# First norm of the first sequence with five row buffers, and the value projection moved inside it

## The chip, the cores and the metric

One Trainium2 chip, eight cores, one program on all of them. Each core has a matrix engine (TensorE, PE in the profile; its weight loads are PEld), VectorE (DVE), ScalarE (ACT), GpSimd (POOL) and SyncE (SP), each with an instruction stream of its own, tied together by semaphores. SP and POOL issue the transfers (DMA), SP on queue q1 and POOL on queue q0. The metric is the device time of the slowest of the eight cores, in microseconds (us).

## The reference, cut to what matters

```
h = rms_norm(x, norm1_g) * (1 + scale1) + shift1      # x (16, 2048, 1024): 16 sequences of 2048 tokens
q, k, v, z, xbc, dt = split(h @ w_in)                 # q, k, v: 8 heads of 128 each
x = x + gate1 * (concat(rms(moba_attention(q, k, v)), rms(ssd(z, xbc, dt))) @ w_out)
h = rms_norm(x, norm2_g) * (1 + scale2) + shift2
x = x + gate2 * conv_ffn(h)
```

The shift, scale and gate of a sequence are rows of silu(c) @ w_ada + b_ada. Two sequences go to each core; no core needs another's data.

## The kernel before, in words

A core runs: the first pieces of the modulation (`pe_ada` and its like), the first norm of sequence 0 (`*_norm`), then for each sequence attention (`*_attn`), the SSD group (`*_ssd`) and a tail with output projection, second norm and feed-forward (`*_tail`). Sequence 1 gets its first norm inside the tail of sequence 0. Where one stage ends and the next overlaps it in memory, all engines meet: `meet` drains an engine and waits until all five have come.

Order generators (`norm_order`, `attn_order`, ...) are walked by every engine; each engine does its part of a unit and waits by semaphore. So an engine works strictly in the generator's order.

The first norm works on 16 token tiles ("rows") of 128 tokens. For each row: SP loads it (`sp_row`, 512 KB) into one of two buffers `rowd`; ACT squares and sums it into `nsq` (`act_row`, tile `nsink`); POOL makes 1/rms (two small operations, `nsq`, `nrs`) and the scaled row `xn` (`pool_row`; four buffers). A buffer is loaded anew when POOL has made `xn` from it. For each pair of rows (`("nt", ...)`) PE transposes 16 blocks of `xn` into four PSUM banks (`pe_nt`), and ACT and DVE drain two banks each into `hT`, with scale and shift (`act_nt`, `dve_nt`).

After the meeting attention begins with v: for each row two units of eight matmuls 128x512 (`("v", tt, 0)` drained by DVE, `("v", tt, 1)` by ACT) into `vtok`; then the q and k units of head 0 (`proj_units`), then the heads.

Transfers around this place. POOL issues `wa` (two pieces of w_ada, 2 MB each as they land), and, before its first row, `wv` and two `wqk`. After the meeting it fills a column of `vtok` with ones, then issues the next piece of w_ada, `wdt`, four `wx` and `wz` (`ada_piece_issue`, `pool_ssd_weights`). At the end of the q and k units of head 0 it issues `wqk` of head 2, scales `wofull` into `woscl` (`wout_scale`), and issues six casts of w_up and w_down from DRAM to DRAM; eight score tiles later, at the unit `gate2`, it waits for the next `wofull` and scales that. SP, after the meeting, loads `wofull`, stores `woscl` and so on, one block after the other (`sp_attn`).

The SBUF map gives `vtok` and `grow` the bytes of `rowa`, `rowb`, `rowd` and `xn` in turn, so v can't be written while rows are in use.

Of the kernel before, what the change touches and what calls it, by code (L numbers as in the profile page):

```python
# [8 lines left out]
BF16 = mybir.dt.bfloat16  # L9
AF = mybir.ActivationFunctionType  # L10
# [4 lines left out]
NSEQ = 2  # L15
# [180 lines left out]

def attn_order(b):

    for tt in range(16):
        yield ("v", tt, 0)  # L200
        yield ("v", tt, 1)
    yield from proj_units(0)
    late, n = [], 0
    for h in range(8):
        side = proj_units(h + 1) if h + 1 < 8 else []
        units, taken = len(side), 0
        n0 = n
        for j in range(4):
            segs = segments(j)
            for si, seg in enumerate(segs):  # L210
                for kt in seg:
                    yield ("s1", h, j, kt)
                    n += 1
                    while late and late[0][0] <= n:
                        yield late.pop(0)[1]
                    if n == n0 + 8:
                        yield ("gate2", h)
                    while side and taken * 30 < (n - n0) * units:
                        yield side.pop(0)
                        taken += 1  # L220
                late.append((n + 2, ("pv", h, j, si)))
            late += [(n + 3, ("fin", h, j)), (n + 6, ("yt", h, j))]
            late.sort(key=lambda d: d[0])
        yield from side
        if h == 7:
            yield from (d[1] for d in late)
        if b == 0:
            yield ("ada", h)
# [79 lines left out]


def norm_order(b):  # L310
    for tt in range(16):
        yield ("row", 0, b, tt)
        if tt % 2:
            yield ("nt", 0, b, tt // 2)


def tail_order(b, more):
# [34 lines left out]
def build(nseq=NSEQ):  # L352
# [5 lines left out]
    x_d = dram("x", [NSEQ, S, D])  # L358
# [62 lines left out]
    hT = base.put("hT", [128, 8, S], BF16)  # L421

    sh = Shelf(base.at, END)
# [7 lines left out]
    sh = Shelf(mix.at, END - 32768)  # L431
# [7 lines left out]
    rowd = sh.ring("rowd", 2, [128, 1024])  # L439
    xn = sh.ring("xn", 4, [128, 1024])  # L440
    nsink = sh.put("nsink", [128, 1024], BF16)
    fhalo = sh.put("fhalo", [128, NJ, 2, 2])
    fcorr = sh.put("fcorr", [128, NJ, 2, 2])
    fcor1 = sh.put("fcor1", [128, NJ, 2, 1])
# [24 lines left out]
    wv = Shelf(wup_at, END).put("wv", [128, 8, 1024], BF16)  # L469
    wq = Shelf(agv_at, END).ring("wqk", 2, [128, 8, 2, 128], BF16)  # L470
    sh = Shelf(agv_at + 8192, w_at)
    vtok = sh.put("vtok", [128, 16, 8, 129], BF16)
    wa2 = sh.ring("wa2", 1, [128, 8, 512], BF16)
    grow = sh.put("grow", [NSEQ, 512])
    qf = sh.ring("qf", 3, [128, 512])
    lnv = sh.put("lnv", [128, 512])
    rs = sh.put("rs", [128, 512])
# [9 lines left out]
    kmf = sh.put("kmf", [128, 8])  # L487
    kmb = sh.put("kmb", [128, 8], BF16)
    wofull = sh.put("wofull", [128, 1024])
    woscl = sh.put("woscl", [128, 1024], BF16)  # L490
    NPT = 10
    sh = Shelf(wup_at, wup_at + 16384)
    PT = sh.ring("PT", NPT, [128, 512], BF16)
# [113 lines left out]
    def pe_nt(e, w, b, p, ring):  # L607
        for kk in range(4):
# [6 lines left out]
                             xn[p % 2 * 2 + i][:, k * 128:(k + 1) * 128], ident_f[:])  # L615
            t.then_inc(*u.filled)

    def pe_norm(e, b):
        e.wait_ge(*consts.at("all"))
        for s in norm_order(b):  # L620
            if s[0] == "nt":
                pe_nt(e, *s[1:], "T4")

    def pe_proj(e, u, w, g):
        e.wait_ge(*u.empty)
# [4 lines left out]
    def pe_attn(e, b):  # L630
        n, slot = 0, {}
        for s in attn_order(b):
            kind, h = s[0], s[1]
            hb = h % 2
            if kind == "v":
                tt, hf = s[1:]
                u = PS.take("A", "v", b, tt, hf)
                e.wait_ge(*u.empty)
                e.wait_ge(*d_wv[0].at(b))
                for k in range(8):  # L640
                    i = e.mm(u.t[:], hT[:, k, tt * 128:(tt + 1) * 128], wv[:, k, hf * 512:(hf + 1) * 512], k == 0, k == 7)
                i.then_inc(*u.filled)
            elif kind == "qk1":
                ti, g = s[2:]
                u = PS.take("A", "qk1", b, h, ti, g)
# [211 lines left out]
    def act_ada(e):  # L857
# [2 lines left out]
        e.wait_ge(*d_const[2].at())  # L860
        e.act(cT[:], cT[:], AF.Silu).then_inc(*act_prep.tick("c"))

    def row_source(e, w, b, tt):
        if w:
            e.wait_ge(*x1_set.at(b, tt, 1))
            return rowa[tt % 3]
        e.wait_ge(*d_rowd[tt % 2].at(b, tt))
        return rowd[tt % 2]

    def act_row(e, w, b, tt):  # L870
        src = row_source(e, w, b, tt)
# [8 lines left out]
    def act_nt(e, w, b, p):  # L880
        scl, sh_ = ((scl1, 0), (scl2, 3))[w]
        for kk in (0, 2):
# [6 lines left out]
                          scale=scl[:, k, b:b + 1], bias=modT[:, sh_, k, b:b + 1])  # L889
            i.then_inc(*u.drained)  # L890

    def act_norm(e, b):
        e.wait_ge(*consts.at("all"))
        for s in norm_order(b):
            (act_row if s[0] == "row" else act_nt)(e, *s[1:])

    def act_attn(e, b):
        n, used = 0, []
        for s in attn_order(b):
            kind, h = s[0], s[1]  # L900
            if kind == "v" and s[2] == 1:
                tt = s[1]
                u = PS.of("v", b, tt, 1)
                e.wait_ge(*u.full)
                e.act(vtok[:, tt, 4:8, 0:128], u.t[:].rearrange("p (a b) -> p a b", b=128), AF.Copy).then_inc(*u.drained)
            elif kind == "qk2":
                ti, g = s[2:]
                u = PS.of("qk2", b, h, ti, g)
                e.wait_ge(*u.full)
                p = h * 8 + ti * 4 + g - 1  # L910
                if p >= 0:
                    e.wait_ge(*q_rs.at(b, p // 8, p // 4 % 2, p % 4))
                e.act(lnv[:], u.t[:], AF.Ln, scale=1.0 / 128, bias=epsT[:, 0:1]).then_inc(*u.drained)
                e.wait_ge(*u.out)
                if p >= 0:
                    e.wait_ge(*qk_done.at(b, p // 8, p // 4 % 2, p % 4))
                e.act(rs[:], lnv[:], AF.Exp, scale=-0.5).then_inc(*q_rs.tick(b, h, ti, g))
            elif kind == "s1":
                j, kt = s[2:]
                c0 = max(0, kt - 4 * j) * 128  # L920
                u = PS.of("s1", b, h, j, kt)
                e.wait_ge(*u.full)
                if n >= NPT:
                    e.wait_ge(*used[n - NPT].full)
                e.act(PT[n % NPT][:, c0:512], u.t[:, c0:512], AF.Exp, scale=128 ** -0.5).then_inc(*u.drained)
                si = 0 if j < 2 else kt // 2
                used.append(PS.of("pv", b, h, j, si, 1))
                n += 1
            elif kind == "fin":
                j = s[2]  # L930
                e.wait_ge(*rcp_set.at(b, h, j))
                if h or j:
                    e.wait_ge(*y_ssq.at(b, h if j else h - 1, (j - 1) % 4))
                for q in range(4):
                    i = e.act(junk4[:, q, :], acc[j % 2][:, q, 0:128], AF.Square, scale=rcp[j % 2][:, q:q + 1],
                              accum_out=ssqh[:, 4 * j + q, h:h + 1])
                i.then_inc(*y_ssq.tick(b, h, j))
            elif kind == "yt":
                j = s[2]
                u = PS.of("yt", b, h, j)  # L940
                e.wait_ge(*u.full)
                e.act(yaT[:, h, j * 512:(j + 1) * 512], u.tb[:, 0:512], AF.Copy).then_inc(*u.drained)
# [186 lines left out]
    def dve_nt(e, w, b, p):  # L1129
        scl, sh_ = ((scl1, 0), (scl2, 3))[w]  # L1130
        for kk in (1, 3):
# [6 lines left out]
                         scl[:, k, b:b + 1], modT[:, sh_, k, b:b + 1], ALU.mult, ALU.add)  # L1138
            i.then_inc(*u.drained)

    def dve_norm(e, b):
        for s in norm_order(b):
            if s[0] == "nt":
                dve_nt(e, *s[1:])

    def dve_attn(e, b):
        for s in attn_order(b):
            kind, h = s[0], s[1]
            hb = h % 2
            if kind == "v" and s[2] == 0:  # L1150
                tt = s[1]
                u = PS.of("v", b, tt, 0)
                e.wait_ge(*u.full)
                e.copy(vtok[:, tt, 0:4, 0:128], u.t[:].rearrange("p (a b) -> p a b", b=128)).then_inc(*u.drained)
            elif kind == "qk1":
                ti, g = s[2:]
                u = PS.of("qk1", b, h, ti, g)
# [277 lines left out]
    def pool_row(e, w, b, tt):  # L1435
        q, r_ = nsq[w][:, tt % 4:tt % 4 + 1], nrs[w][:, tt % 4:tt % 4 + 1]
        e.wait_ge(*n_sq.at(w, b, tt))
        e.ts(q, q, 1.0 / D, EPS, ALU.mult, ALU.add).then_inc(*n_var.tick(w, b, tt))
        e.wait_ge(*n_var.at(w, b, tt))
        if tt >= 4:  # L1440
            e.wait_ge(*n_xn.at(w, b, tt - 4))
        e.tt(r_, q, halfT[:], ALU.pow).then_inc(*n_rs.tick(w, b, tt))
        e.wait_ge(*n_rs.at(w, b, tt))
        p = xn_before(w, b, tt // 2)
        if p:
            e.wait_ge(*PS.of("nt", *p, 3).full)
        e.ts(xn[tt // 2 % 2 * 2 + tt % 2][:], (rowa[tt % 3] if w else rowd[tt % 2])[:], r_, None, ALU.mult).then_inc(
            *n_xn.tick(w, b, tt))

    def pool_norm(e, b):  # L1450
        for s in norm_order(b):
            if s[0] == "row":
                pool_row(e, *s[1:])
# [18 lines left out]

    def pool_attn(e, b, zero):
        n = 0
        e.memset(vtok[:, :, :, 128], 1.0).then_inc(*zeroed.tick("vone", b))
        if b == 0:
            ada_piece_issue(e, 0)
        pool_ssd_weights(e, b)
# [158 lines left out]
            e.dma(t, src).then_inc(*d_const[i].tick())  # L1637

    def sp_row(e, b, tt):
        if tt >= 2:  # L1640
            e.wait_ge(*n_xn.at(0, b, tt - 2))
        elif b:
            e.wait_ge(*gate_ok.at(b - 1, tt))
        e.dma(rowd[tt % 2][:], x_d[b, tt * 128:(tt + 1) * 128, :]).then_inc(*d_rowd[tt % 2].tick(b, tt))

    def sp_norm(e, b):
        for s in norm_order(b):
# [245 lines left out]
```

## Time and profile before

| | us |
|---|---|
| runs shown (3): median, lowest to highest | 3371.59, 3105.73 to 3407.24 |
| the profiled execution's own time | 3105.13 |
| its span, slowest core (core 4) | 3103.6 |
| spans of the eight cores | 3081.7 to 3103.6 |

| engine | busy us | share of the span |
|---|---|---|
| PE | 2586.5 | 83% |
| DVE | 1967.0 | 63% |
| ACT | 1621.1 | 52% |
| POOL | 1349.6 | 43% |

Shares over the whole span are an average over stages with different limits. The chain that ended last is 50% PE, 15% ACT, 14% DVE, 13% "issue" (the engine waited for nothing that the profile shows) and 4% DMA. The change touches only the first 200 us or so; the views below are of that stretch of core 4, and of one place in the tail.

### The profile page before, as it was taken

The numbers are of one execution on the slowest core, as the hardware profiler recorded it, in microseconds if no ns is written. First come the engines' busy times: TensorE is split into PE (matmuls) and PEld (weight loads), VectorE is DVE, ScalarE is ACT, GpSimd is POOL, SyncE is SP. The second block draws the span as 40 slices with busy tenths as digits, with TensorE's granted clock in tenths as the row PEclk, the third lists the DMA queues.
The fourth block names the chain that finished last, engine by engine and source line by source line (L and its number), as shares of the span: only waits on it lengthen the run. The fifth ranks groups of instructions, "written<-read, shape, count | busy, mean of one in ns | idle before, by whom it ended". The sixth has DMA issues, their size and how long they took to land.

```text
span 3103.6 us, 55103 instructions; the slowest of 8 cores (3081.7 to 3103.6 us)
## 1 busy us (share of the span) xinstructions
PE 2586.5 (83%) x14797; PEld 1354.2 (44%) x15072; DVE 1967.0 (63%) x3842; ACT 1621.1 (52%) x3396; POOL 1349.6 (43%) x2618
## 2 busy tenths in 40 slices
PE   1677778768887999999999778776888889999999
PEld 1334444435554444444444344443555534444444
DVE  0236666666774569877751666665766645987784
ACT  2336677656655345544421677775565633544441
POOL 4223343236645566655211322223554455755511
PEclk9799999889999999999999998988998999999999
DMA  8546768332313455444442000003222153644342
GB/s 152 112 57 94 107 104 110 67 48 35 42 28 92 146 174 180 163 156 146 141 123 48 15 15 8 8 1 55 35 39 31 29 182 111 234 132 140 133 143 82
DMA packets 86571, 288.54 MB, mean 93 GB/s; under 512 B 10168, under 2 KB 18488, under 8 KB 83776
## 3 DMA queue, kind: packets, MB, share of 16 engines
q0 software_dynamic: 55872, 175.73, 26.9%
q1 hardware_dynamic: 30400, 109.27, 10.7%
q8 instruction: 133, 2.18, 0.3%
q14 instruction: 166, 1.36, 0.2%
HBM read 319.09 MB, written 55.07 MB: 121 GB/s over the span
## 4 chain that ended last, share of the span: by engine, by line
PE 50%; ACT 15%; DVE 14%; issue 13%; DMA 4%; POOL 3%; ACTq 1%; DVEq 1%; SPq 0%; POOLq 0%; another core or an unknown queue 0%
PE ps L115 47%; DVE xT L136 3%; DVE ag L136 2%; PE ps L118 2%; ACT junk L121 2%; ACT PT L121 2%; ACT lnv L121 2%; DMA rowd<-x 2%; DVE av L136 1%; ACT rs L121 1%; DVE rowb L124 1%; ACT xT L121 1%; DVE bcf L136 1%; DMA rowd<-bgate 1%; DVE qf L140 1%
## 5 line engine op out<-in xcount | busy, mean ns | idle before, releaser
L115 PE MATMUL ps<-hT,wup 128*128 128x512 bf16 x2757 | 620.1, 380 | 19.0 <-DVE ag L136 14.9
L115 PEld LDWEIGHTS ps<-hT,wup 128*128 128x128 bf16 x2816 | 273.5, 98 | 356.8 <-issue 37.8
L121 ACT ACTIVATE PT<-ps 128x512 bf16<-128x512 f32 (+3 forms) x640 | 307.1, 525 | 158.4 <-PE ps L115 133.7
L115 PE MATMUL ps<-wdn,actT 128*128 128x512 bf16 x1379 | 310.2, 379 | 2.0 <-DVE actT L124 0.4
L124 POOL TENSOR_TENSOR sq<-qf 128x512 bf16<-128x512 f32 x128 | 145.8, 1139 | 355.5 <-DVE qf L140 355.0
L136 DVE SCALAR_TENSOR_TENSOR ag<-ps,pfm_sb,ag 128x511 f32<-128x511 f32 x352 | 263.4, 748 | 40.7 <-ACT ag L121 7.2
L136 DVE SCALAR_TENSOR_TENSOR av<-ps,pfm_sb,av 128x511 f32<-128x511 f32 x352 | 263.3, 748 | 33.1 <-DVE av L124 0.9
L124 POOL TENSOR_TENSOR rowa<-rowa,rowb 128x512 f32<-128x512 f32 x128 | 162.3, 1268 | 236.9 <-DVE rowb L124 235.0
L115 PE MATMUL ps<-hT,wqk 128*128 128x512 bf16 x985 | 253.2, 400 | 8.1 <-ACT lnv L121 2.7
L121 ACT ACTIVATE ag<-ag 128x512 f32<-128x512 f32 x176 | 110.9, 630 | 255.6 <-DVE ag L136 255.6
L115 PE MATMUL ps<-qT,kT 128*128 128x512 bf16 (+3 forms) x600 | 193.2, 360 | 55.9 <-ACT PT L121 21.7
L115 PE MATMUL ps<-vtok,PT 128*128 128x129 bf16 x2176 | 203.2, 235 | 43.0 <-POOL PT L155 30.7
L115 PEld LDWEIGHTS ps<-wdn,actT 128*128 128x128 bf16 x1408 | 137.7, 98 | 166.6 <-issue 0.9
L115 PEld LDWEIGHTS ps<-vtok,PT 128*128 128x128 bf16 x2176 | 154.8, 105 | 109.6 <-issue 90.9
L155 POOL TENSOR_SCALAR_AFFINE_SELECT PT<-PT 128x128 bf16<-128x128 bf16 x256 | 83.4, 334 | 265.8 <-ACT PT L121 261.9
L115 PE MATMUL ps<-hT,wx 128*128 128x512 bf16 x746 | 185.6, 393 | 8.5 <-DVE xT L136 6.4
L136 DVE SCALAR_TENSOR_TENSOR xT<-ps,pfm_sb,xT 128x511 f32<-128x511 f32 (+2 forms) x192 | 143.7, 749 | 51.7 <-ACT xT L121 33.0
L133 POOL TENSOR_SCALAR fcorr<-fhalo,pfm_sb 128x2 f32<-128x2 f32 x264 | 120.0, 454 | 119.5 <-DVE av L136 69.4
L159 POOL DMA_DIRECT2D wup<-w_up_bf x176 | 103.8, 590 | 144.8 <-PE ps L115 107.5
L136 DVE SCALAR_TENSOR_TENSOR acc<-ps,msk,acc 128x129 f32<-128x129 f32 x576 | 158.7, 343 | 3.9 <-PE ps L115 3.0
L121 ACT ACTIVATE ag<-ps,pfm_sb 128x512 f32<-128x512 f32 x176 | 135.9, 772 | 45.8 <-PE ps L115 45.4
L115 PEld LDWEIGHTS ps<-hT,wqk 128*128 128x128 bf16 x1024 | 100.3, 101 | 121.5 <-issue 30.5
(189 smaller groups left out, 5088.0 us busy)
## 6 DMA issues: line engine op xcount, KB each, us to landing
wup<-w_up_bf POOLq DMA_DIRECT2D x176, 512.0 KB, 4.3
wx<-w_xbc POOLq DMA_DIRECT2D x96, 256.0 KB, 3.9
rowd<-x SPq DMA_DIRECT2D x32, 512.0 KB, 3.7
rowa<-x SPq DMA_DIRECT2D x32, 512.0 KB, 3.6
x_scr<-rowa SPq DMA_DIRECT2D x32, 512.0 KB, 2.6
rowa<-x_scr SPq DMA_DIRECT2D x32, 512.0 KB, 4.9
y<-rowa SPq DMA_DIRECT2D x32, 512.0 KB, 2.7
w_up_bf<-w_up POOLq DMA_DIRECT2D x22, 512.0 KB, 17.8
```

Source lines behind the costliest of these rows:

```text
L115: return NO_INST if self.h is None else self.h.matmul(out, lhsT=lhsT, rhs=rhs, start=start, stop=stop)
L118: return NO_INST if self.h is None else self.h.transpose(out=out, in_=in_, identity=ident)
L121: return NO_INST if self.h is None else self.h.activation(out=out, in_=in_, func=func, **kw)
L124: return NO_INST if self.h is None else self.h.tensor_tensor(out=out, in0=in0, in1=in1, op=op)
L133: return self.h.tensor_scalar(out=out, in0=in0, scalar1=s1, scalar2=s2, op0=op0, op1=op1)
L136: return NO_INST if self.h is None else self.h.scalar_tensor_tensor(out=out, in0=in0, scalar=scalar, in1=in1, op0=op0, op1=op1)
L140: return NO_INST if self.h is None else self.h.tensor_copy(out=out, in_=in_)
L155: return NO_INST if self.h is None else self.h.affine_select(out=out, in_=in_, pattern=pattern, compare_op=op, fill=fill, base=base, chann ...
L159: return NO_INST if self.h is None else self.h.dma_start(out=out, in_=in_)
```

## The change

`norm_order` now loads and squares rows two pairs ahead of their transposes, and puts the four v units of a pair behind the transposes of the next pair. `attn_order` has the v units only for sequence 1. In the first norm of sequence 0 rows use five buffers (the two `rowd` and the three `rowa`). `vtok`, `woscl` and `grow` move to bytes behind `xn`. The ones column of `vtok` is written ahead of the rows for sequence 0. The code of the v units moves into `pe_v`, `act_v` and `dve_v`, unchanged.

```diff
 def attn_order(b):
-    for tt in range(16):
-        yield ("v", tt, 0)
-        yield ("v", tt, 1)
+    if b:
+        for tt in range(16):
+            yield ("v", tt, 0)
+            yield ("v", tt, 1)
     yield from proj_units(0)
...
 def norm_order(b):
-    for tt in range(16):
-        yield ("row", 0, b, tt)
-        if tt % 2:
-            yield ("nt", 0, b, tt // 2)
+    rows = [[("row", 0, b, 2 * p), ("row", 0, b, 2 * p + 1)] for p in range(8)] + [[], [], []]
+    yield from rows[0] + rows[1]
+    for p in range(9):
+        if p < 8:
+            yield ("nt", 0, b, p)
+        yield from rows[p + 2]
+        if p:
+            for tt in (2 * p - 2, 2 * p - 1):
+                yield ("v", tt, 0)
+                yield ("v", tt, 1)
...
     sh = Shelf(agv_at + 8192, w_at)
-    vtok = sh.put("vtok", [128, 16, 8, 129], BF16)
     wa2 = sh.ring("wa2", 1, [128, 8, 512], BF16)
-    grow = sh.put("grow", [NSEQ, 512])
...
+    sh = Shelf(xn_end, w_at)
+    vtok = sh.put("vtok", [128, 16, 8, 129], BF16)
     woscl = sh.put("woscl", [128, 1024], BF16)
+    grow = sh.put("grow", [NSEQ, 512])
...
+    def pe_v(e, b, tt, hf):
+        u = PS.take("A", "v", b, tt, hf)
+        e.wait_ge(*u.empty)
+        e.wait_ge(*d_wv[0].at(b))
+        for kk in (2, 3):
+            e.wait_ge(*PS.of("nt", 0, b, tt // 2, kk).out)
+        for k in range(8):
+            i = e.mm(u.t[:], hT[:, k, tt * 128:(tt + 1) * 128], wv[:, k, hf * 512:(hf + 1) * 512], k == 0, k == 7)
+        i.then_inc(*u.filled)
...
+    def row_buf(w, b, tt):
+        return rowa[tt % 3] if w else rowd[tt % 2] if b else (rowd + rowa)[tt % 5]
...
     def pool_norm(e, b):
+        e.memset(vtok[:, :, :, 128], 1.0).then_inc(*zeroed.tick("vone", b))
...
     def pool_attn(e, b, zero):
         n = 0
-        e.memset(vtok[:, :, :, 128], 1.0).then_inc(*zeroed.tick("vone", b))
+        if b:
+            e.memset(vtok[:, :, :, 128], 1.0).then_inc(*zeroed.tick("vone", b))
...
     def sp_row(e, b, tt):
-        if tt >= 2:
-            e.wait_ge(*n_xn.at(0, b, tt - 2))
+        k = 2 if b else 5
+        if tt >= k:
+            e.wait_ge(*n_xn.at(0, b, tt - k))
         elif b:
             e.wait_ge(*gate_ok.at(b - 1, tt))
-        e.dma(rowd[tt % 2][:], x_d[b, tt * 128:(tt + 1) * 128, :]).then_inc(*d_rowd[tt % 2].tick(b, tt))
+        e.dma(row_buf(0, b, tt)[:], x_d[b, tt * 128:(tt + 1) * 128, :]).then_inc(*row_load(b, tt).tick("row", b, tt))
```

How the order of instructions moves, PE first, in the first norm from the end of the second pair's transposes on (`ident_f,xn` are transposes, `wv,hT` the v matmuls):

```order
 L118 MATMUL ps<-ident_f,xn_92 128x128 x2
 L118 MATMUL ps<-ident_f,xn_93 128x128 x2
+L115 MATMUL ps<-wv,hT 128x512 x32
 L118 MATMUL ps<-ident_f,xn_90 128x128 x2
 L118 MATMUL ps<-ident_f,xn_91 128x128 x2
```

32 v matmuls (one pair's) now stand between the transposes of two pairs; this comes six times. Behind the last pair's transposes PE has this:

```order
 L118 MATMUL ps<-ident_f,xn_92 128x128 x2
 L118 MATMUL ps<-ident_f,xn_93 128x128 x2
-L115 MATMUL ps<-wv,hT 128x512 x256
+L115 MATMUL ps<-wv,hT 128x512 x64
 L115 MATMUL ps<-hT,wqk_137 128x512 x24
```

Of 256 v matmuls in one run, 64 are left there, and the meeting now stands between them and the `wqk` matmuls instead of ahead of them. On ACT, at the start of the first norm (`nsink` is the square of a row, `hT` the drain of a transposed pair; in brackets the semaphores waited for):

```order
 L121 ACTIVATE nsink,nsq_66<-rowd_88 128x1024 [waits consts,d_rowd0]
 L121 ACTIVATE nsink,nsq_66<-rowd_89 128x1024 [waits d_rowd1,n_sq]
+L121 ACTIVATE nsink,nsq_66<-rowa_83 128x1024 [waits d_rowa0,n_sq]
+L121 ACTIVATE nsink,nsq_66<-rowa_84 128x1024 [waits d_rowa1,n_sq]
 L121 ACTIVATE hT<-ps,modT,s_59 128x256 [waits dve_prep,bank_full4]
```

The squares of rows 2 and 3 now stand ahead of the drains of the first pair. On POOL, at the end of the first norm:

```order
-L133 TENSOR_SCALAR xn_93<-rowd_89,nrs_68 128x1024 [waits n_rs]
-L152 MEMSET vtok 128x128 [waits phase_done]
-L159 DMA wa_140<-w_ada 128x8x512
+L133 TENSOR_SCALAR xn_93<-rowd_88,nrs_68 128x1024 [waits n_rs]
+L159 DMA wa_139<-w_ada 128x8x512 [waits phase_done]
 L159 DMA wdt<-w_dt 128x128
 L159 DMA wx_127<-w_xbc 128x1024
```

The memset has left its place at the meeting; the weight transfers still come behind the meeting (`phase_done`), which itself now comes behind v.

## Rows read from the trace of the kernel before

**Rows 1.** Chain that ended last, first 350 us: start us, length us, what.

```profile
2.91 47.22 DMA rowd<-x
...
63.27 2.38 PE ps L118 x10
...
110.47 2.38 PE ps L118 x10
...
124.76 10.74 PE ps L115 x49
```

**Rows 2.** Timeline, one pair of rows: start us, us, engine, instruction, [idle before <-releaser].

```profile
35.91 1.06 ACT L121 ACTIVATE nsink<-rowd 128x1024 bf16<-128x1024 f32 x1 [12.16 <-DMA rowd<-x]
...
50.27 1.06 ACT L121 ACTIVATE nsink<-rowd 128x1024 bf16<-128x1024 f32 x1 [13.21 <-DMA rowd<-x]
...
54.66 1.02 ACT L121 ACTIVATE hT<-ps,modT,s 128x256 bf16<-128x256 f32 x2 [3.24 <-PE ps L118]
...
59.25 1.06 ACT L121 ACTIVATE nsink<-rowd 128x1024 bf16<-128x1024 f32 x1 [0.83 <-DMA rowd<-x]
...
62.01 1.12 POOL L133 TENSOR_SCALAR xn<-rowd,nrs 128x1024 f32<-128x1024 f32 x1 [0.17 <-POOL nrs L124]
...
63.27 3.22 PE L118 MATMUL ps<-ident_f,xn 128*128 128x128 f32 x14 [1.60 <-POOL xn L133]
```

**Rows 3.** Timeline of PE, 178 to 240 us: head 0's projections and first scores.

```profile
179.80 5.34 PE L115 MATMUL ps<-hT,wqk 128*128 128x512 bf16 x24
...
202.96 3.07 PE L115 MATMUL ps<-hT,wqk 128*128 128x512 bf16 x8
```

**Rows 4.** Timeline of PE in the tail, transposes between matmuls.

```profile
1030.32 1.89 PE L115 MATMUL ps<-wout,hT 128*128 128x512 bf16 x8
1032.05 1.91 PE L118 MATMUL ps<-ident_f,xn 128*128 128x128 f32 x16
1033.79 1.89 PE L115 MATMUL ps<-wout,yaT 128*128 128x512 bf16 x7
```

**Rows 5.** Windows: start:end us, length, engines' busy us, granted clock, DMA share, GB/s.

```profile
100.00:110.00 10.00, 3.88 (x16) 3.13 (x16) 1.99 (x4) 4.22 (x8) 4.27 (x7) 0.50 0.38 110
140.00:150.00 10.00, 9.95 (x47) 4.51 (x46) 2.08 (x3) 1.80 (x3) 0.00 (x0) 1.00 1.11 162
1030.00:1035.00 5.00, 5.00 (x33) 3.25 (x31) 2.49 (x3) 2.30 (x4) 2.41 (x5) 1.00 0.28 108
```

**Rows 6.** Tile vtok: instructions with ns min/median/max, first and last start us.

```profile
L140 DVE CAST vtok<-ps x16: 693/694/695, 126.5 to 178.3; 128x512 bf16<-128x512 f32 x16
L121 ACT ACTIVATE vtok<-ps x16: 599/599/601, 128.3 to 180.1; 128x512 bf16<-128x512 f32 x16
```

**Rows 7.** Timeline, the meeting: DVE's last drain ahead of it.

```profile
123.25 1.00 DVE L133 TENSOR_SCALAR hT<-ps,s,modT 128x256 bf16<-128x256 f32 x2 [0.71 <-PE ps L118]
```

**Rows 8.** Timeline of POOL, 100 to 260 us.

```profile
124.90 0.96 POOL L159 DMA_DIRECT2D wa<-w_ada  x1
...
128.50 0.57 POOL L159 DMA_DIRECT2D wz<-w_z  x1
182.64 1.04 POOL L124 TENSOR_TENSOR sq<-qf 128x512 bf16<-128x512 f32 x1 [53.58 <-DVE qf L140]
...
229.55 1.11 POOL L133 TENSOR_SCALAR woscl<-wofull,pfm_sb 128x1024 bf16<-128x1024 f32 x1 [13.13 <-DMA wofull<-w_out]
```

**Rows 9.** Timeline of POOL behind that, the next scale of wofull.

```profile
250.65 1.13 POOL L133 TENSOR_SCALAR woscl<-wofull,pfm_sb 128x1024 bf16<-128x1024 f32 x1
```

**Rows 10.** DMA issues, 119 to 165 us: count, KB each, us from issue to landing.

```profile
wz<-w_z POOLq DMA_DIRECT2D x1, 2048.0 KB, 31.5
```

**Rows 11.** DMA issues, 198 to 212 us, same columns.

```profile
wofull<-w_out SPq DMA_DIRECT2D x1, 512.0 KB, 28.6
w_out_bf<-woscl SPq DMA_DIRECT2D x1, 256.0 KB, 14.1
```

**Rows 12.** Page, part 6: rows of x over the whole span, same columns.

```profile
rowd<-x SPq DMA_DIRECT2D x32, 512.0 KB, 3.7
```

More of the change, by code:

```diff
@@ L441, in build @@
     nsink = sh.put("nsink", [128, 1024], BF16)
+    xn_end = sh.at
     fhalo = sh.put("fhalo", [128, NJ, 2, 2])
@@ L489, in build @@
     wofull = sh.put("wofull", [128, 1024])
+    assert sh.at <= xn_end
+    sh = Shelf(xn_end, w_at)
+    vtok = sh.put("vtok", [128, 16, 8, 129], BF16)
     woscl = sh.put("woscl", [128, 1024], BF16)
+    grow = sh.put("grow", [NSEQ, 512])
     NPT = 10
@@ L622, in pe_norm @@
                 pe_nt(e, *s[1:], "T4")
+            elif s[0] == "v":
+                pe_v(e, b, *s[1:])
     def pe_proj(e, u, w, g):
@@ L635, in pe_attn @@
             if kind == "v":
[L636 to L642, printed above, removed]
+                pe_v(e, b, *s[1:])
             elif kind == "qk1":
@@ L861, in act_ada, with row_load @@
         e.act(cT[:], cT[:], AF.Silu).then_inc(*act_prep.tick("c"))
+    def row_buf(w, b, tt):
+        return rowa[tt % 3] if w else rowd[tt % 2] if b else (rowd + rowa)[tt % 5]
+    def row_load(b, tt):
+        return d_rowd[tt % 2] if b else (d_rowd + d_rowa)[tt % 5]
     def row_source(e, w, b, tt):
@@ L866, in row_source @@
             return rowa[tt % 3]
-        e.wait_ge(*d_rowd[tt % 2].at(b, tt))
-        return rowd[tt % 2]
+        e.wait_ge(*row_load(b, tt).at("row", b, tt))
+        return row_buf(w, b, tt)
     def act_row(e, w, b, tt):
@@ L890, in act_nt, with act_v @@
             i.then_inc(*u.drained)
+    def act_v(e, b, tt, hf):
+        if hf == 1:
+            u = PS.of("v", b, tt, 1)
+            e.wait_ge(*u.full)
+            e.act(vtok[:, tt, 4:8, 0:128], u.t[:].rearrange("p (a b) -> p a b", b=128), AF.Copy).then_inc(*u.drained)
     def act_norm(e, b):
@@ L894, in act_norm @@
         for s in norm_order(b):
-            (act_row if s[0] == "row" else act_nt)(e, *s[1:])
+            if s[0] == "v":
+                act_v(e, b, *s[1:])
+            else:
+                (act_row if s[0] == "row" else act_nt)(e, *s[1:])
     def act_attn(e, b):
@@ L900, in act_attn @@
             kind, h = s[0], s[1]
[L901 to L905, printed above, removed]
+            if kind == "v":
+                act_v(e, b, *s[1:])
             elif kind == "qk2":
@@ L1139, in dve_nt, with dve_v @@
             i.then_inc(*u.drained)
+    def dve_v(e, b, tt, hf):
+        if hf == 0:
+            u = PS.of("v", b, tt, 0)
+            e.wait_ge(*u.full)
+            e.copy(vtok[:, tt, 0:4, 0:128], u.t[:].rearrange("p (a b) -> p a b", b=128)).then_inc(*u.drained)
     def dve_norm(e, b):
@@ L1144, in dve_norm @@
                 dve_nt(e, *s[1:])
+            elif s[0] == "v":
+                dve_v(e, b, *s[1:])
     def dve_attn(e, b):
@@ L1149, in dve_attn @@
             hb = h % 2
[L1150 to L1154, printed above, removed]
+            if kind == "v":
+                dve_v(e, b, *s[1:])
             elif kind == "qk1":
@@ L1446, in pool_row @@
             e.wait_ge(*PS.of("nt", *p, 3).full)
-        e.ts(xn[tt // 2 % 2 * 2 + tt % 2][:], (rowa[tt % 3] if w else rowd[tt % 2])[:], r_, None, ALU.mult).then_inc(
+        e.ts(xn[tt // 2 % 2 * 2 + tt % 2][:], row_buf(w, b, tt)[:], r_, None, ALU.mult).then_inc(
             *n_xn.tick(w, b, tt))
     def pool_norm(e, b):
+        e.memset(vtok[:, :, :, 128], 1.0).then_inc(*zeroed.tick("vone", b))
         for s in norm_order(b):
```

## The prediction

> **What bounds the kernel now.** I read the chain of waits over the first 350 us first, since the change touches only the time until head 0 begins. There the chain goes through three stretches [rows 1]. Until about 50 us it is the transfer of the first rows of x: row 0 is squared at 35.91 and row 1 only at 50.27, both times with ACT idle for a transfer [rows 2]. Then come the pairs of the first norm; the transposes of pair 1 end the chain at 63.27 and those of pair 6 at 110.47, so a pair takes 47.20 / 5 = 9.44 us. Then, from 124.76, the chain is PE alone: 256 v matmuls until the first `wqk` matmul at 179.80 [rows 3], 55.04 us, 0.215 us each, 6.88 us for the 32 of a pair.
>
> The windows say what is idle in which stretch [rows 5]. In 10 us of the first norm PE is busy 3.88, ACT 4.22, POOL 4.27, DVE 1.99 and the DMA engines 0.38 of the time: nothing is full, a row simply goes round (load, square, scale, transpose, drain) with two buffers. In 10 us of v PE is busy 9.95 and ACT and DVE about 2. So the first norm has a free PE and v has free everything else; each could cover the other.
>
> **The change, part by part.** I call the time of the first `wqk` matmul M; before, M = 179.80. What comes ahead of it is worked out first, then what the shift does to what follows.
>
> *Where PE's unbroken work can begin.* Rows 0 and 1 stand first in SP's queue as before, so they land as before. Row 3 is squared at 59.25, straight behind its landing [rows 2]. With five buffers it is asked for at once, but it stands behind rows 0 to 2 and the weights in the same 16 engines, so I take no gain. ACT now squares rows 2 and 3 ahead of the drains of pair 0: these move from 54.66 to about 60.5 (59.25 + 1.06 and a short read of the sum), and with twice 1.02 end near 62.5. DVE's two drains don't move. Row 3 is scaled until 62.01 + 1.12 = 63.13, as before, so the transposes of pair 1 run at 63.27 to 66.49 as before: the later drains cost nothing, because row 3's scaling ends after them. If they were late, each us would cost one.
>
> *From there to the end of v.* PE has eight blocks of v (8 x 6.88 = 55.0) and the transposes of pairs 2 to 7. Their price: 14 took 3.22 in the first norm, so 16 take 3.68 [rows 2]; in the tail, between matmuls, 16 take 1033.79 - 1032.05 = 1.74 [rows 4]. These are the bounds; I take 1.74, as the new place, with 32 matmuls on either side, is most like the tail: 6 x 1.74 = 10.4. The clock read 0.50 (of two levels, 1.2 and 2.4 GHz) late in the first norm and 1.00 in the tail's row and in v [rows 5]. The first matmuls behind a slow stretch cost more: eight took 3.07 at 202.96 [rows 3] where eight take 1.89 [rows 4]; I add this 1.2 once. End of v: 66.5 + 55.0 + 10.4 + 1.2 = 133.1.
>
> The Trainium skill speaks against this price. Its page "TensorE: Matmul & The Clock Gate", section "Part 4: PE-mode transpose", says that for transposes "HAM K=8/8 doesn't engage", that is, the full clock. This trace agrees for the first norm alone (0.50) and not for the tail's mixture (1.00); by the page the clock would fall in each pair, which is the first rival below.
>
> *Could another engine set the pair's time?* A pair costs PE 6.88 + 1.74 = 8.6. ACT: two squares 2 x 1.06 and their short reads, two drains 2 x 1.02, two copies of v 2 x 0.60 [rows 6], under 6. DVE: drains about 2.0 and copies 2 x 0.69, 3.4. POOL as before about 4. DMA 3.8 of 10. All are below 8.6. The scaling of a pair has the whole period of the pair ahead of it to finish in, and a row's load that of two and a half pairs. So I cost rows, squares and drains behind pair 1 at nothing: PE's v work covers them.
>
> *The meeting.* It moves behind v. Before, PE went from v to `wqk` without a gap; now the last copy of v must end first. The last one began at 180.1, 0.3 behind the last matmul, and takes 0.60 [rows 6]; from DVE's last drain (123.25 + 1.00) to the first matmul behind the meeting at 124.76 it was 0.5 [rows 1, 7]. M = 133.1 + 0.3 + 0.6 + 0.5 = 134.5, and the gain until there is 179.8 - 134.5 = 45.3.
>
> *POOL behind the meeting.* The memset goes to where POOL waits for row 0 (free). But seven issues, 124.90 to 129.07 [rows 8], were covered by v and now stand ahead of POOL's first square of q. That began 182.64 - 179.80 = 2.8 behind M; the issues now end about 3.7 behind it. The square takes 1.04, so it is done at M + 4.8, and PE comes for it only when its 24 matmuls are through, 5.3 behind M [rows 3]. Covered, narrowly; without that cover it would be 1 us.
>
> *The transfers behind the meeting.* Those seven ran from 124.90 until `wz` landed at 128.50 + 31.5 = 160.0 [rows 8, 10], 35 us under v. They now run from M to M + 35, into the end of head 0's projections. The place where this can hurt is POOL's wait for the second `wofull`: it ended at 229.55, M + 49.8, after 13.1 us of idling [rows 8], and POOL's masks for head 0, and so PE, stand behind it. That `wofull` is issued behind a store; the store took 14.1 and the load landed 28.6 after its issue [rows 11], both beside full POOL queues, and row 1 took 50.27 - 35.91 = 14.4 beside the weight loads [rows 2]. Three transfers of SP, beside different traffic and of two sizes, took about 14 each: what they wait for is that POOL's queue is not empty, not how much is in it. So I take 0: the wait moves with M. Bounds: if `wofull` had to wait for all that POOL queued, 35 + 28.6 = 63.6, it would land 14 later; if one of the two transfers met an empty queue, 14 earlier. The third `wofull`: its scale stood at 250.65 [rows 9], M + 70.9; POOL's queue is now empty at about M + 63.6, and a store and a load at 3.7 each [rows 12] make M + 71. I cost it at nothing, but its cover is gone; at the loaded price (two times 14 from M + 51) it would be 8 late.
>
> *The sum.* 45.3 and nothing given back: 3105.13 - 45.3 = 3059.8, about **3060 us**. It is made against the profiled execution (span 3103.6). That agrees with the lowest of the runs shown, 3105.73; their median, 3371.59, is 8.6% above it, and none of these rows explains that, so the forecast is for an execution like the profiled one.
>
> **The rivals.**
>
> *The clock falls in each pair.* The transposes then cost 3.68 in all six pairs (6 x 1.94 = 11.6), and the first eight v matmuls of the seven later blocks 1.2 more each (8.4): 20 given back, 3080 us. For it: 0.50 in the first norm. Against it: 1.00 in the tail, where 16 transposes stand between runs of matmuls as they will here. This is the case of the page above.
>
> *POOL's backlog delays `wofull`.* It lands 14 later, head 0 waits so much longer: 3074. For it: 28.6 is long for 0.5 MB, and that was with less ahead of it. Against it: 14 for each of three unlike transfers.
>
> *Rows still set the pace, and v adds to it.* If the pairs kept 9.44 and v came on top, M = 66.5 + 6 x (9.44 + 6.88) + 2 x 6.88 + 1.4 = 179.6: no change, 3105. The change would not have done what it says. For it only that ACT and POOL work in strict order; against it the sums per engine.
>
> *Slower: PE stays at half clock through the whole stage.* Place: the pair loop. Price: v matmuls at twice 0.215, so 256 x 0.43 = 110.1, transposes 6 x 3.68 = 22.1; M = 66.5 + 110.1 + 22.1 + 1.4 = 200, 20 later than before: 3125. It turns to a loss once the mean v matmul costs over 0.351 (179.8 - 1.4 - 66.5 - 22.1 = 89.8 for 256), so with 63% of them at half clock. Against it: 1.00 throughout v and in the tail.
>
> **How the numbers follow.** Chances: the forecast 0.62; clock in each pair 0.15; backlog 0.14; rows' pace 0.03; half clock throughout 0.03; a larger gain, with the wait for `wofull` shortened by one transfer and no slow first matmuls (3060 - 15 = 3045 or less), 0.03. The range 3044 to 3088 takes in forecast, both middle rivals with room for a late third `wofull`, and leaves out about 0.15. Two per cent, about what a measurement of this kernel can tell from no change, is 62 us: more than the stage can give even if all goes well: PE's own eight blocks of each kind (69 us) can't start before row 1 is squared at 50.27, so M stays above 121 and the gain below 59. So faster by over 2% has 0.05, slower 0.03 (none of the rivals reaches it), within 2% 0.92.
>
> **What would show it.** In the profile after: transposes of pair 1 at about 63, then blocks of v with 16 transposes between them, 8.6 us apart, PE busy over 9.5 in 10 us and clock 1.00; the first `wqk` matmul near 134.5; the chain through PE there, not through `nsink` or `xn`. A period of 10 to 12 with transposes at 3.7 is the first rival, 16 the third. POOL's second scale of `wofull` should stand 50 behind the first `wqk`; 60 and more is the backlog. What would make it wrong without a rival of mine: rows 2 and 3 landing later than 59, which moves everything by as much, or a wait of head 1 on weights that came too late.

## The result, and the profile after

| | us |
|---|---|
| changed kernel, median of 4 runs (lowest to highest) | 3059.28 (3057.66 to 3062.68) |
| kernel before beside it, median of 4 runs (lowest to highest) | 3239.52 (3105.73 to 3407.24) |
| ratio, 95% interval | 0.9846 (0.9834 to 0.9858) |
| profiled execution, and its span (core 6) | 3062.68, 3061.1 |

In some executions the cores of one or both dies run at a lower granted clock throughout; the ratios, here and below, leave those out, which is why they don't equal the quotient of the medians. A ratio of 0.9846 on 3105 is a gain of 47.8 us (44 to 52).

The chain of waits of the changed kernel, core 6, first 300 us (start us, length us, what):

```profile
2.92 47.59 DMA rowd<-x
...
62.95 1.13 POOL xn L133
64.22 3.12 PE ps L118 x14
67.34 6.91 PE ps L115 x32
74.25 1.75 PE ps L118 x16
75.99 6.91 PE ps L115 x32
...
119.26 13.83 PE ps L115 x64
```

Against [rows 1] the first piece is the same, the transfer of the first rows. From 67.34 the chain is PE alone: a block of 32 v matmuls, 16 transposes, and so on, 8.65 a pair, with no step through ACT, POOL or a transfer. The pair of 9.44 and the 55 us of v behind it have become one stretch.

Windows of the same core (start:end us, length, busy us of PE, PEld, DVE, ACT, POOL with counts, granted clock, DMA share, GB/s):

```profile
100.00:110.00 10.00, 10.00 (x61) 6.19 (x60) 3.44 (x7) 6.25 (x13) 3.72 (x6) 1.00 0.01 2
140.00:150.00 10.00, 9.05 (x42) 3.81 (x41) 6.38 (x9) 7.44 (x11) 4.97 (x5) 1.00 1.14 149
```

In [rows 5] PE was busy 3.88 of 10 at 100 us, at 0.50; now 10.00 at 1.00, and ACT, next in load, 6.25. The DMA share there is 0.01: with the lead every row has long landed. At 140 us the core is already in head 0.

The timeline of PE at the start of head 0, and of POOL behind the meeting, core 6 (start us, us, engine, instruction, [idle before <-releaser]):

```profile
134.16 5.34 PE L115 MATMUL ps<-hT,wqk 128*128 128x512 bf16 x24 [1.09 <-ACTq L1777]
139.75 0.38 PE L115 MATMUL ps<-sq,ones_b 128*128 128x512 bf16 x1 [0.24 <-POOL sq L124]
```
```profile
134.38 0.96 POOL L159 DMA_DIRECT2D wa<-w_ada  x1 [25.84 <-ACTq L1777]
...
137.97 0.56 POOL L159 DMA_DIRECT2D wz<-w_z  x1
138.52 3.06 POOL L124 TENSOR_TENSOR sq<-qf 128x512 bf16<-128x512 f32 x3
...
183.65 1.12 POOL L133 TENSOR_SCALAR woscl<-wofull,pfm_sb 128x1024 bf16<-128x1024 f32 x1 [11.20 <-DMA wofull<-w_out]
...
204.67 1.13 POOL L133 TENSOR_SCALAR woscl<-wofull,pfm_sb 128x1024 bf16<-128x1024 f32 x1
```

M, the first `wqk` matmul, is 134.16 here and 132.1 to 134.7 over the eight cores (before 178.4 to 182.1). The second scale of `wofull` stands at M + 49.5, the third at M + 70.5, where they stood before [rows 8, 9]: the whole shift of M is kept. M fell by 45.3 to 48.6 on each of the eight cores, and their spans by 28.1 to 65.3; the difference arises behind this stretch.

### The profile page after: what moved, and what is told of

Read it like the earlier page. It is cut to its first block, busy times and chain, and to the rows that moved or that the text cites. A ratio compares the mean times of both kernels' runs of the same rounds, so it can differ in the third digit from the quotient of the medians.

```text
span 3061.1 us, 55375 instructions; the slowest of 8 cores (3027.3 to 3061.1 us)
## 1 busy us (share of the span) xinstructions
PE 2602.9 (85%) x15072; PEld 1346.4 (44%) x15072; DVE 1965.4 (64%) x3842; ACT 1619.4 (53%) x3396; POOL 1349.9 (44%) x2618
## 4 chain that ended last, share of the span: by engine, by line
PE 51%; ACT 14%; DVE 14%; issue 12%; DMA 5%; POOL 2%; ACTq 0%; DVEq 0%; another core or an unknown queue 0%; SPq 0%; POOLq 0%
PE ps L115 49%; DVE ag L136 3%; DVE xT L136 3%; ACT junk L121 2%; PE ps L118 2%; ACT PT L121 2%; DMA wofull<-w_out 2%; ACT lnv L121 2%; DMA rowd<-x 2%; ACT rs L121 1%; DVE rowb L124 1%; ACT ag L121 1%; DVE bcf L136 1%; ACT xT L121 1%; DMA rowd<-bgate 1%
## 5 line engine op out<-in xcount | busy, mean ns | idle before, releaser
L115 PE MATMUL ps<-hT,wqk 128*128 128x512 bf16 x1024 | 261.7, 403 | 6.1 <-ACT lnv L121 3.1
L115 PE MATMUL ps<-qT,kT 128*128 128x512 bf16 (+3 forms) x640 | 207.4, 366 | 51.0 <-ACT PT L121 21.5
L115 PE MATMUL ps<-vtok,PT 128*128 128x129 bf16 x2176 | 202.3, 234 | 40.8 <-POOL PT L155 28.1
L115 PE MATMUL ps<-hT,wx 128*128 128x512 bf16 x768 | 194.1, 402 | 6.4 <-DVE xT L136 6.4
```

The costliest lines, as they stand in the source:

```text
L115: return NO_INST if self.h is None else self.h.matmul(out, lhsT=lhsT, rhs=rhs, start=start, stop=stop)
```

## The experiments

Each kernel is the changed one with one edit, the last two with several. M and the second scale of `wofull` (as M + ...) are given over the eight cores of one execution. Some cores are left out: two in no_lead, two_bufs and extra_sbuf and four in backlog, whose v blocks ran longer and whose M came 10 to 14 later (in two_bufs on core 6 a pair took 10.50 instead of 8.65, at a granted clock of 0.81 instead of 1.00, and M was 145.2); and cores 4 to 7 of lead_only, two of which did the same. The ratio is to the kernel before, run beside it on the same chip.

| kernel | M | 2nd scale, M + | ratio, 95% interval |
|---|---|---|---|
| before | 178.4 to 182.1 | 47.2 to 49.8 | 1 |
| changed | 132.1 to 134.7 | 46.8 to 49.5 | 0.9846 (0.9834 to 0.9858) |
| lead_only | 148.7 to 151.1 | 48.0 to 49.1 | 0.9914 (0.9884 to 0.9944) |
| no_lead | 181.8 to 185.3 | 46.4 to 48.5 | 1.0037 (0.9994 to 1.0081) |
| lead_one | 131.1 to 133.5 | 45.7 to 49.5 | 0.9822 (0.9794 to 0.9851) |
| two_bufs | 131.0 to 132.8 | 46.1 to 48.8 | 0.9840 (0.9790 to 0.9891) |
| backlog | 132.8 to 134.6 | 59.5 to 63.6 | 0.9882 (0.9822 to 0.9942) |
| early | 133.5 to 137.6 | 48.1 to 50.8 | 0.9844 (0.9822 to 0.9866) |
| casts_ada | 132.5 to 135.0 | 38.6 to 42.5 | 0.9816 (0.9797 to 0.9836) |
| extra_sbuf | 131.5 to 134.0 | 42.3 to 46.5 | 0.9794 (0.9748 to 0.9841) |
| extra_dram | 131.7 to 133.9 | 43.7 to 47.8 | 0.9851 (0.9820 to 0.9882) |
| wq_later | 126.5 to 129.8 | 45.9 to 49.6 | 0.9819 (0.9799 to 0.9838) |
| all3 | 125.9 to 131.0 | 36.8 to 38.2 | 0.9801 (0.9779 to 0.9824) |
| both | 126.0 to 128.2 | 38.6 to 40.9 | 0.9769 (0.9734 to 0.9805) |

### Which part of the change brings the gain

**lead_only**: rows ahead and five buffers, v back in attention.

```diff
 def attn_order(b):
-    if b:
-        for tt in range(16):
+    for tt in range(16):
+        yield ("v", tt, 0)
+        yield ("v", tt, 1)
...
 def norm_order(b):
-        if p:
-            for tt in (2 * p - 2, 2 * p - 1):
-                yield ("v", tt, 0)
-                yield ("v", tt, 1)
```

> Five row buffers and rows two pairs ahead, but v back in attention, behind the meeting. Theory A (the gain is the overlap: PE's own 6.88 us of v and 1.74 us of transposes fill a pair's time, and buffers and lead only have to keep the rows out of its way): without v a pair falls from 9.44 us to what ACT and POOL need, 5 to 6 us, so the first norm ends 6 x 4 = 24 us earlier than in the kernel before, v then takes its 55 us alone, the first wqk matmul comes near 156 and the time is about 3081 us. Theory B (the gain came from the rows' round, with buffers and lead; v inside adds little): near the changed kernel, wqk near 135 to 140, 3060 to 3065 us.

PE in this kernel, core 1:

```profile
72.33 3.65 PE L118 MATMUL ps<-ident_f,xn 128*128 128x128 f32 x16 [1.06 <-POOL xn L133]
77.07 3.63 PE L118 MATMUL ps<-ident_f,xn 128*128 128x128 f32 x16 [1.09 <-POOL xn L133]
81.78 1.72 PE L118 MATMUL ps<-ident_f,xn 128*128 128x128 f32 x14 [1.08 <-POOL xn L133]
...
95.80 55.41 PE L115 MATMUL ps<-wv,hT 128*128 128x512 bf16 x256 [1.41 <-DVEq L1772]
```

Lead and five buffers together halve the pair, 4.7 instead of 9.44, and bring M from 180 to 149 to 151: 30 of the 46 us, more than the 24 expected. This kernel still pays for v in full. v inside brings the other 16. Which of the two, lead or buffers, shortens the pair when v is not inside was not tried.

**no_lead**: five buffers and v inside, but each pair's rows squared right ahead of its transposes.

```diff
-    yield from rows[0] + rows[1]
     for p in range(9):
         if p < 8:
+            yield from rows[p]
             yield ("nt", 0, b, p)
-        yield from rows[p + 2]
```

> Five buffers and v inside, but each pair's rows are squared right ahead of that pair's transposes, as in the kernel before. Theory A: a pair's rows are then squared on ACT behind the drains of the pair before and behind the copies of v, and scaled on POOL behind that (two squares 2.5 us, POOL's steps about 4), so PE waits some us in each pair: 10 to 12 us a pair instead of 8.65, 8 to 20 us in all, 3068 to 3080 us. Theory B' (with the buffers full ahead, the lead is worth nothing): 3060 us.

Both theories missed: the whole gain is gone. PE, then ACT, core 0:

```profile
66.35 6.88 PE L115 MATMUL ps<-wv,hT 128*128 128x512 bf16 x31 [0.22 <-issue]
77.56 0.66 PE L118 MATMUL ps<-ident_f,xn 128*128 128x128 f32 x2 [4.33 <-POOL xn L133]
79.88 3.22 PE L118 MATMUL ps<-ident_f,xn 128*128 128x128 f32 x14 [1.66 <-POOL xn L133]
```
```profile
73.32 0.60 ACT L121 ACTIVATE vtok<-ps 128x512 bf16<-128x512 f32 x1 [2.85 <-PE ps L115]
73.82 1.05 ACT L121 ACTIVATE nsink<-rowa 128x1024 bf16<-128x1024 f32 x1
```

The squares of a pair now stand behind the last copy of v on ACT, which ends with PE's block. So PE first does its block, then waits for square, 1/rms, scaling: 17 a pair, the 9.44 and the 6.88 one after the other. This is the third rival of the prediction (a pair of 16.3, M = 179.6), here with 181.8 to 185.3; it takes only another order on ACT.

**lead_one**: one pair of lead instead of two.

```diff
-    yield from rows[0] + rows[1]
+    yield from rows[0]
     ...
-        yield from rows[p + 2]
+        yield from rows[p + 1]
```

> Rows are loaded and squared one pair ahead of their transposes instead of two; five buffers and v inside as in the changed kernel. Theory A (what counts is only that a pair's squares stand ahead of the copies of v on ACT, which one pair of lead does, since the squares of pair p+1 then stand in front of the v of pair p-1): pairs stay at 8.6 to 9.0, M 133 to 137, 3057 to 3064. Rival (the round of a row, 9.44 for a pair before, is longer than the 8.65 of a period, so with one pair of lead the scaled row comes late in each pair): pairs of 9.5 to 12, M 140 to 160, 3066 to 3085.

Theory A holds: the period is 8.65 and M no later than with two pairs. With no_lead this shows the cause: what counts is that the squares stand ahead of the copies of v on ACT, not how far.

**two_bufs**: rows in the two `rowd` alone (their semaphores and SP's wait to match); lead and v as changed.

```diff
-        return rowa[tt % 3] if w else rowd[tt % 2] if b else (rowd + rowa)[tt % 5]
+        return rowa[tt % 3] if w else rowd[tt % 2]
...
```

> The changed kernel with two row buffers as before (order, lead and v inside are left). Theory A: a row's round through two buffers was 9.44 us a pair, 0.8 more than PE's 8.65, so six pairs cost 5 us: first wqk matmul near 139, time about 3064 us. Theory B: the five buffers carry most of the gain, so most of the 46 us go: wqk near 170, 3095 us.

Both theories missed: M and the period of 8.65 stay; with v inside, the five buffers bring nothing that the runs can tell. ACT waits for rows here without PE noticing (core 2):

```profile
73.41 1.06 ACT L121 ACTIVATE nsink<-rowd 128x1024 bf16<-128x1024 f32 x1 [3.16 <-DMA rowd<-x]
```

### What sets the second scale of wofull

**backlog**: one more transfer of w_z behind `wz`, to a scratch array in DRAM (2 MB as written).

```diff
         pool_ssd_weights(e, b)
+        if b == 0:
+            e.dma(wz_x, wz_d).then_inc(*d_extra.tick("x"))
```

> The changed kernel with one transfer added behind wz on POOL's queue: w_z cast once more into a DRAM scratch that nothing reads (4 MB read, 2 MB written), some 20 us more of backlog. Theory A (a transfer of SP takes about 14 us whenever POOL's queue isn't empty, however much is in it): the second scale of wofull stays 50 us behind the first wqk matmul; the third, whose store and load then find POOL's queue full, comes late by up to 9: time 3059 to 3069 us. Rival (SP's transfer comes through only when POOL's backlog is done): the second scale comes 10 to 20 later, 60 to 70 us behind the first wqk matmul, and the time is 3070 to 3080 us.

The rival is right: 59.5 to 63.6 instead of 46.8 to 49.5. So the wait is not a fixed price.

**early**: `wdt`, `wx`, `wz` issued behind row 5 inside the first norm.

```diff
+                if b == 0 and s[3] == 5:
+                    pool_ssd_weights(e, b)
...
-        pool_ssd_weights(e, b)
+        if b:
+            pool_ssd_weights(e, b)
```

> The transfers of wdt, four wx and wz for sequence 0 are issued inside the first norm, behind row 5 on POOL, where the DMA engines are idle half of the time; behind the meeting only the piece of w_ada is left. M is the first wqk matmul (134 in the changed kernel). Theory A (SP's store and load of wofull are slowed by the casts of w_up and w_down that POOL issues at the end of head 0's projections, not by what was queued earlier): the second scale of wofull stays at M+49 to M+50, no gain from it; only POOL's first square of q comes about 2.5 sooner, so 0 to 1 us gained: 3057 to 3060. Rival (what POOL has queued ahead decides, as the run with the extra transfer behind wz suggests, where 21 us more cost 10): about 24 us of queue less, the second scale at M+38 to M+44, PE's wait behind head 0 shrinks from 7 to about 0 to 3, 3051 to 3055. Against both: the loads now stand beside rows 6 and 7 and may delay them, which would show as a pair longer than 8.65.

Theory A: with all those loads out of the way the second scale doesn't come sooner. The store of `woscl` takes 18.0 to 20.8 here and the load of `wofull` behind it 26.9 to 29.6, close to the 14.9 to 18.9 and 25.2 to 27.9 of the changed kernel. On four cores one pair took 9.9 to 13.1 instead of 8.65, so M is later by up to 3.

**casts_ada**: the six casts of w_up and w_down move from the unit `gate1` to the unit `ada`, at the end of the head.

```diff
             elif kind == "ada":
                 ada_piece_issue(e, h + 1)
-            elif kind == "gate1" and b == 0:
                 for j in range(3 * h, min(3 * h + 3, NJ)):
                     e.dma(wup_b[j], wup_d[j]).then_inc(*d_cast.tick("up", j))
                     e.dma(wdn_b[j], wdn_d[j]).then_inc(*d_cast.tick("dn", j))
```

> The six casts of w_up and w_down for each head are issued at the end of the head (with the next piece of w_ada) instead of in the middle, ahead of the second scale of wofull. Theory A (the casts, DRAM to DRAM with a change of type, are what SP's store and load of wofull share the engines with): the second wofull has the engines nearly to itself, its scale is done when POOL reaches it, M+37 to M+43, PE's wait of 7 behind head 0 is nearly gone, and that once (later heads have their wofull in time): 3051 to 3054, with M unchanged at 134. Rival (the loads queued behind the meeting set the price): the second scale stays at M+48 to M+50 and the time at 3057 to 3061. If later heads get a new wait from casts that come late, the time is above 3062.

Theory A again: the second scale comes 7 to 8 sooner (mean 40.8 instead of 48.5), and PE's wait for POOL's masks behind head 0 (4.9 to 9.2 over the cores of the changed kernel, 6.98 on core 6) is gone.

**extra_sbuf** and **extra_dram**: twins of backlog with three eighths of w_z, to unused SBUF or to DRAM (the first line is extra_sbuf's, the second extra_dram's).

```diff
+            e.dma(wzx[:], wz_d[:, 0:3]).then_inc(*d_extra.tick("x"))
+            e.dma(wz_x, wz_d[:, 0:3]).then_inc(*d_extra.tick("x"))
```

> One extra transfer behind wz: three eighths of w_z once more, into bytes of SBUF that nobody uses (0.79 MB as it lands), about 8 us of transfers more in POOL's queue. Its twin below sends the same to a scratch array in DRAM. Theory A (what slows SP's store and load of wofull is POOL's traffic from DRAM to DRAM, not loads into SBUF): the second scale stays at M+47 to M+50 (mean over the cores 48.5, as in the changed kernel), 3057 to 3061. Rival (the amount): it comes 3 to 5 later, mean M+52, 3061 to 3066.

> The twin: the same three eighths of w_z, to a scratch array in DRAM. Both theories, by the larger transfer of this kind (10 for 2 MB): the second scale 3 to 5 later, mean M+52, 3061 to 3066. If instead it stays at M+48 to M+50, the price of the larger one is not in proportion to its size.

Both missed: with more in the queue the second scale came 2 to 4 *sooner*, and the twins differ by little. DMA issues at the end of head 0's projections (count, KB each, us from issue to landing), the changed kernel, core 0:

```profile
wofull<-w_out SPq DMA_DIRECT2D x1, 512.0 KB, 25.7
w_out_bf<-woscl SPq DMA_DIRECT2D x1, 256.0 KB, 16.5
```

backlog, core 3:

```profile
wofull<-w_out SPq DMA_DIRECT2D x1, 512.0 KB, 37.4
w_out_bf<-woscl SPq DMA_DIRECT2D x1, 256.0 KB, 29.8
```

casts_ada, core 0:

```profile
wofull<-w_out SPq DMA_DIRECT2D x1, 512.0 KB, 20.3
w_out_bf<-woscl SPq DMA_DIRECT2D x1, 256.0 KB, 16.6
```

extra_sbuf, core 0:

```profile
wofull<-w_out SPq DMA_DIRECT2D x1, 512.0 KB, 20.8
w_out_bf<-woscl SPq DMA_DIRECT2D x1, 256.0 KB, 14.3
```

all3 (below: neither these loads ahead nor the casts beside), core 0:

```profile
wofull<-w_out SPq DMA_DIRECT2D x1, 512.0 KB, 6.0
w_out_bf<-woscl SPq DMA_DIRECT2D x1, 256.0 KB, 4.5
```

SP issues the load 0.4 behind the store. So on core 0 of the changed kernel the load lands behind the store by 25.7 + 0.4 - 16.5 = 9.6. Over the cores this is 9.2 to 11.2 there, 2.9 to 4.1 without the casts beside it (3.7 is a row alone [rows 12]), 6.1 to 8.7 with the small extra transfer to SBUF, 7.6 to 11.6 in backlog. The store takes 14 to 19 in all of these but backlog, where it takes about 30. Two prices, then: the store's, beside whatever POOL has queued, and the load's, beside the casts.

What is shown: the casts cost the load 6 to 7 (mean 10.1 against 3.5), and a 2 MB transfer to DRAM costs the store 13. The earlier loads cost nothing only as long as the casts stand beside the store, as in early; without the casts they cost it 10: 14.3 to 16.3 in both, 4.4 to 6.3 in all3, which differ in these loads alone. So either of the two is enough to hold the store up, and early alone could not show this. Where `wz` is queued ahead, the store lands with it: within 1.1 of its landing on every core of the changed kernel, casts_ada and both, within 3.3 in the two small extras. That fits a store that waits for what POOL queued before it, but backlog doesn't fit: there it lands 11 to 17 behind `wz` and 2 to 7 ahead of the extra transfer. In the small extra's case the casts stand further back in POOL's queue, which fits the shorter load; that this is why was not tried. Why 2 MB delay the store and 0.79 MB don't stays open.

### What is left in this stretch

**wq_later**: the two `wqk` loads go behind POOL's row 3.

```diff
+                if s[3] == 3:
+                    wq_issue(e, b, 0)
+                    wq_issue(e, b, 1)
...
-        wq_issue(e, b, 0)
-        wq_issue(e, b, 1)
+        if b:
+            wq_issue(e, b, 0)
+            wq_issue(e, b, 1)
```

> The two wqk loads (1 MB) for heads 0 and 1 of sequence 0 are issued behind POOL's row 3 instead of ahead of row 0. Theory A (until pair 1 is transposed only the landing of rows 0 to 3 counts, and these share the engines with POOL's weight loads): rows 2 and 3 land 5 to 6 sooner, v begins at 61 to 62 instead of 67, M 128 to 129 instead of 134, the whole 3053 to 3055. Rival (a row is held up because POOL's queue is not empty, not by how much is in it; wv and the pieces of w_ada are still there): M stays at 133 to 135, 3058 to 3061. Third: wv, no longer ahead of the same rows, lands too late for the first v matmul, which would show as PE waiting for a transfer at the first v block.

Theory A: v begins at 59.5 to 62.6 instead of 65.1 to 67.2, and the gain stays to the end. The head of the chain, the landing of rows 0 to 3, does give way to less weight traffic ahead of it.

**all3**: early, casts_ada and wq_later together. **both**: casts_ada and wq_later alone.

> The three moves together: wdt, wx and wz early, the casts at the end of each head, wqk behind row 3. If each cause is what it is taken for: 6 from the rows (M 128 to 129), 7 to 9 from the second scale of wofull (at M+37 to M+40, no PE wait behind head 0), 1 from the first square of q: 3043 to 3047. If the queue's depth alone counts the moves of casts and of loads give the same 7 once, not twice: the same time. If the weight transfers, now six more inside the first norm, delay rows 6 to 9, M is 131 to 136 and the time 3048 to 3055.

> The two moves that gained each by itself, together: the casts at the end of each head and wqk behind row 3, without the early loads. If they are independent (one shortens the stretch ahead of M by 6, the other PE's wait behind head 0 by 7): M 127 to 130, the second scale of wofull at M+40 to M+43, no PE wait of 5 or more there, 3044 to 3048. If they share something (the rows' start brings the stretch behind M forward, but later transfers keep their time), only one counts: 3051 to 3053.

In all3 POOL no longer waits for the second `wofull` at all (the scale follows the work ahead of it without a gap), yet its ratio is no better than that of both. Its M is 1.8 later in the mean (128.5 against 126.7), and the 1.6 that POOL waits in both is covered: PE has no wait there that it doesn't have in all3. POOL in both, core 3:

```profile
167.28 1.66 POOL L133 TENSOR_SCALAR woscl<-wofull,pfm_sb 128x1024 bf16<-128x1024 f32 x1 [1.59 <-DMA wofull<-w_out]
```

both has the lowest ratio of the kernels, 0.9769 (0.9734 to 0.9805), below the changed kernel's interval; the five runs in its ratio took 3041.3, 3041.7, 3042.0, 3052.1 and 3059.7. M and the second scale show both moves at once, as expected; in the ratio its interval still overlaps those of casts_ada and wq_later.

## Why the time came out as forecast, and why calling it no change was wrong

**The step that failed** is the last one: "Two per cent, about what a measurement of this kernel can tell from no change, is 62 us", and with it "faster by over 2% has 0.05" and "within 2% 0.92". The sum before it was 45.3 of 3105, 1.46%, with 94% of the chance on a gain of 25 or more. The four runs of the changed kernel lie within 5.0 us and the interval of the ratio is 0.12% to either side: 1.5% is told from no change ten times over. Among the experiments the widest interval is 0.6% to either side. The spread I had in front of me, 3105.73 to 3407.24, is not the resolution of such a comparison. A gain worked out at 45 with a bound of 59 should have been put down as a gain, not as no change.

**Where v begins**: 66.5 forecast, 65.1 to 67.2 measured, mean 66.3. Row 3 was squared at 60.59 on core 6, 1.3 later than I took it; other cores had it sooner.

**Block and transposes**: 8.62 forecast, 8.65 measured; the transposes are 1.74 to 1.75 for 16, as in the tail [rows 4]. The first rival, a half-priced clock in each pair, did not occur: no transposes between blocks took 3.68. Those of pair 1, with no matmuls of v ahead of them, took 3.12 for 14 (core 6), about the 3.22 of the kernel before. I had put this price down to a half clock, but the granted clock where it was paid reads 1.00 in both kernels (64.0 to 67.3 here, 62 to 67 before); the 0.50 I set beside it stands 40 us later. The page "TensorE: Matmul & The Clock Gate" of the Trainium skill (section "Part 4: PE-mode transpose") says that transposes don't bring on the full clock. The longer price of pair 1 would fit that, the granted clock there doesn't; the mixture fits in neither, and lead_only has transposes by themselves at both prices.

**The 1.2 for slow first matmuls**: the first block was longer by 0.4, 0.9, 1.2 and 1.4 on four cores and by nothing on the other four. Mean 0.5, a term too large by 0.7.

**The meeting**: 1.4 forecast, 1.07 measured (133.09 to 134.16).

**POOL's issues**: forecast to end at M + 3.7 and covered by 0.5; they began 0.2 behind M, not 0.5 ahead of it, ended at M + 4.4, and PE waited 0.24. The cover was gone, at a quarter of the 1 us I had put on it.

**The transfers**: the forecast that the second scale moves with M, and the third too, held (M + 49.5, M + 70.5 against 49.8 and 70.9). The reason given for it was half right: "what they wait for is that POOL's queue is not empty, not how much is in it". The first half fits: the store took 14 to 21 in the changed kernel, in early (no loads ahead) and in casts_ada (no casts), and 4.4 to 6.3 with neither, in all3. The second doesn't: backlog shows that a larger queue can cost 10 to 15, up to the bound of 63.6 that I had given to the second rival. My working also left out the casts, which hold the load for 6 to 7. In the kernel before, where `wz` had landed at 160.0 and the store went out some 20 behind M, the casts alone held it; in the changed kernel `wz` and the casts do. The wait kept its length because either is enough, and that was luck: nothing in my working says it.

**Rows at nothing**: right, and two_bufs shows that it would have been right with the old buffers too. I had argued from busy sums per engine (ACT under 6 of 8.6). no_lead has the same sums and loses everything: the sums are necessary, the order on ACT decides. My text gave that only half a sentence ("only that ACT and POOL work in strict order").

## What to carry to other kernels

When two stages with different limits are laid over each other, read the strict order of the engine that serves both: work that the next step waits for has to stand ahead of the copies that end with the present block; one unit of lead did, and none lost the whole gain. Set the bar for "no change" by the interval of a ratio measured side by side, not by the spread of the runs shown. And once a stretch is bound by one engine, look for what is queued ahead of its first operand: moving 1 MB of weights behind the first rows brought M forward by 6 us, and moving six casts behind a load that an engine waits for took away a wait of PE of 5 to 9.

## What was not expected of the hardware

- The same transposes at the same granted clock have two prices. In lead_only, core 1, the windows from 67 to 87 us all read 1.00; 16 transposes take 3.65 at 72.33, and 14 take 1.72 at 81.78 (its rows stand above), with only transposes on PE in between:

```profile
72.00:77.00 5.00, 3.65 (x16) 3.28 (x16) 1.99 (x4) 4.32 (x11) 3.90 (x7) 1.00 0.70 211
...
82.00:87.00 5.00, 2.39 (x21) 1.98 (x20) 1.90 (x4) 4.84 (x10) 3.85 (x7) 1.00 0.21 87
```

So a window's 1.00 doesn't say that a matmul there runs at the full rate; the duration of a known instruction does.
- A store of 256 KB took 4.4 to 6.3 in all3, 12 to 21 in the other kernels, with loads or casts or both in the other engine's queue, and about 30 in backlog, with 2 MB more there, but not with 0.79 MB more: its price is neither fixed nor in proportion to the queue.
